# The gates of one token block placed by accumulating indirect DMAs instead of by matmuls

### What is the reference?

```python
D_MODEL, SEQ = 2048, 512
N_KEYS, N_EXPERTS = 128, 128 * 128
PEER_HEADS, PEER_TOPK, PEER_TOK_BLOCK = 8, 16, 128

def peer_ffn(xn, w_pq, sub_keys, u, v):
    B, S, D = xn.shape
    T = B * S
    xt = xn.reshape(T, D)
    q = (xt @ w_pq).reshape(T, PEER_HEADS, 2, PEER_HALF)
    s = jnp.einsum('thcd,hcnd->thcn', q, sub_keys,
                   preferred_element_type=jnp.float32)
    s1, i1 = lax.top_k(s[:, :, 0], PEER_TOPK)
    s2, i2 = lax.top_k(s[:, :, 1], PEER_TOPK)
    cand = (s1[..., :, None] + s2[..., None, :]).reshape(T, PEER_HEADS, PEER_TOPK * PEER_TOPK)
    cidx = (i1[..., :, None] * N_KEYS + i2[..., None, :]).reshape(T, PEER_HEADS, PEER_TOPK * PEER_TOPK)
    top_s, pos = lax.top_k(cand, PEER_TOPK)
    idx = jnp.take_along_axis(cidx, pos, axis=-1)
    g = jax.nn.softmax(top_s, axis=-1).astype(xn.dtype)
    n_blk = T // PEER_TOK_BLOCK
    E = PEER_HEADS * PEER_TOPK

    def block(args):
        xb, ib, gb = args
        ub = u[ib]
        h = jax.nn.gelu(jnp.einsum('ted,td->te', ub, xb), approximate=False)
        vb = v[ib]
        return jnp.einsum('te,ted->td', gb * h, vb)

    out = lax.map(block, (xt.reshape(n_blk, PEER_TOK_BLOCK, D),
                          idx.reshape(n_blk, PEER_TOK_BLOCK, E),
                          g.reshape(n_blk, PEER_TOK_BLOCK, E)))
    return out.reshape(B, S, D)

def setup_inputs(seed: int = 0) -> dict:
    key = jax.random.key(seed)
    ks = jax.random.split(key, 14)
    f32 = jnp.float32
    nrm = lambda k, shape, scale: jax.random.normal(k, shape, f32) * scale
    return {
        "x": jax.random.normal(ks[0], (BATCH, SEQ, D_MODEL), f32),
        "attn_norm_g": 1.0 + nrm(ks[1], (DEPTH, D_MODEL), 0.02),
        "w_in": nrm(ks[2], (DEPTH, D_MODEL, D_IN), D_MODEL ** -0.5),
        "b_forget": 3.0 + nrm(ks[3], (DEPTH, N_FOX_HEADS), 0.5),
        "q_norm_g": 1.0 + nrm(ks[4], (DEPTH, HEAD_DIM), 0.02),
        "k_norm_g": 1.0 + nrm(ks[5], (DEPTH, HEAD_DIM), 0.02),
        "w_out": nrm(ks[6], (DEPTH, D_MIX, D_MODEL), D_MIX ** -0.5),
        "ffn_norm_g": 1.0 + nrm(ks[7], (DEPTH, D_MODEL), 0.02),
        "w_peer_q": nrm(ks[8], (DEPTH, D_MODEL, PEER_HEADS * PEER_DKEY), D_MODEL ** -0.5),
        "peer_sub_keys": nrm(ks[9], (DEPTH, PEER_HEADS, 2, N_KEYS, PEER_HALF), PEER_HALF ** -0.5),
        "peer_u": nrm(ks[10], (DEPTH, N_EXPERTS, D_MODEL), D_MODEL ** -0.5),
        "peer_v": nrm(ks[11], (DEPTH, N_EXPERTS, D_MODEL), PEER_HEADS ** -0.5),
    }

def reference(...):
    h = x + hybrid_mixer(rmsnorm(x, attn_norm_g), ...)
    return h + peer_ffn(rmsnorm(h, ffn_norm_g), ...)
```

### What does the change do?

The gates of token block 0 are no longer built by matmuls: 64 batches (blocks 1 and 2) remain, and they start at unit 32 instead of unit 16. The gate array in DRAM is zeroed for block 0 by 32 transfers of 256 KB in the first half of the program. VectorE computes for each token and slot the cell's number, and GpSimd issues 128 indirect DMAs, each adding 128 values of 4 bytes to cells of that array, behind the pair gathers in its instruction stream: none behind the first three, one or two behind the rest of the first 32, two or three behind the last 16. Ahead of every sixteenth it waits for all earlier ones to land. The units at which the pair dots stand move: 32 of 48 now stand in units 9 to 31, up to two in a unit, and 16 in units 33 to 51.

```diff
-GATE_FROM = 16
+GATE_BLOCKS = (1, 2)
+BATCHES = 32 * len(GATE_BLOCKS)
+GATE_FROM = 32
 GATE_STEP = 2
-GATE_UNITS = DB * 32 // GATE_STEP
+GATE_UNITS = BATCHES // GATE_STEP
 GATE_PARTS = (2, 5)
 LOOK_ORDER = (2, 0, 1, 3)
-LOOK_AT = {1: GATE_FROM, 3: GATE_FROM + 38}
-TURN_AT = (13, GATE_FROM + 12, GATE_FROM + 28)
-PAIR_TURN = GATE_FROM + 40
+LOOK_AT = {0: 8, 1: 24, 3: 56}
+TURN_AT = (29, 31)
+PAIR_TURN = GATE_FROM + 24
 GM = 6
 SLOTS = PH * TOPK
 PN = SLOTS // PQ
-ACT_ROWS = [_b for _b in range(0, (TD - PT - PB) // 4, 2 * GATE_STEP)]
+ACT_ROWS = [_b for _b in range(0, BATCHES - (PT + PB) // 4, 2 * GATE_STEP)]
 assert GATE_STEP == 2
 QB = P // PB
 NB = SLOTS // QB
-DOT_UNITS = sorted([8, 9, 11, 12, 13, 14, 15] + list(range(20, 39)) + list(range(21, 38, 3)) +
-                   list(range(40, 52)) + list(range(42, 52, 3)))
-assert len(DOT_UNITS) == PN + NB and DOT_UNITS[PN - 1] == 38 and DOT_UNITS[PN] == 40
-assert GATE_FROM == 16 and UT % 16 == 0 and FULL == UT // GT and PAIR_TURN < GATE_FROM + (SLOTS - PB - PT) // 4 + 32
+DOT_UNITS = sorted([9, 11] + list(range(12, 24)) + [12, 14, 15, 17, 18, 20, 21, 23] + [24, 26] +
+                   2 * list(range(28, 32)) + [_k for _k in range(33, 52) if _k not in (36, 41, 46)])
+assert len(DOT_UNITS) == PN + NB and DOT_UNITS[PN - 1] == 31 and DOT_UNITS[PN] == 33
+assert UT % 16 == 0 and PAIR_TURN + 3 <= GATE_FROM + (BATCHES - (PB + PT) // 4) // GATE_STEP + 1
+FILL = P // GT * GRP * GT
...
+        where = at(12336, P).bitcast(U32)
+        pb_idx = at(12464, NB).bitcast(U32)
+        pb_dots = at(12464 + NB, NB)
+        expert_u = at(0, P).bitcast(U32)
+        expert_m = at(P, P).bitcast(U32)
+        partial = at(2 * P, P)
...
+        gate_cells = gate_dram.rearrange("g p c (n o) -> (g p c n) o", o=1)
...
+            def zero_gates(g):
+
+                sp.dma_start(gate_groups[g][:, 0:FILL], zeros).then_inc(gates_zeroed, 16)
+
+            sp.wait_ge(const_base, 1)
             for n in (1, 2):
                 load(sp, n, w_in[n - 1])
             with sp.Fori(0, (N_OUT - 3) // 2) as i:
                 for k in (3, 4):
                     load(sp, k, w_in[i * 2 + k - 1], i, 2)
+                zero_gates(i)
...
+                zero_gates(i + (N_OUT - 3) // 2)
...
-                for q in range(NGC):
+                for q in range(BATCHES // 8):
                     if k == GATE_FROM + 1 + (8 * q + 7) // GATE_STEP:
                         sp.wait_ge(gate_out, 8 * q + 8 + len(GATE_BANKS))
-                        sp.dma_start(gate_chunks[q], gate_piece.rearrange("p (g n) -> p g n", g=NGRP)
+                        sp.dma_start(gate_chunks[GATE_BLOCKS[0] * P // GT + q], gate_piece.rearrange("p (g n) -> p g n", g=NGRP)
                                      ).then_inc(gate_stored, 16)
...
-            sp.wait_ge(gate_stored, 16 * NGC + 16)
+            sp.wait_ge(gate_stored, 16 * (BATCHES // 8) + 16)
+            sp.wait_ge(scattered, 16 * SLOTS)
...
+            def scatter_gate(j):
+
+                if j == 0:
+                    pool.wait_ge(gates_zeroed, 16 * NGRP)
+                    pool.wait_ge(placed, 1)
+                    pool.wait_ge(gwt_done, 1)
+                elif j % TOPK == 0:
+                    pool.wait_ge(scattered, 16 * j)
+                nc.gpsimd.indirect_dma_start(
+                    out=gate_cells, out_offset=bass.IndirectOffsetOnAxis(ap=where[:, j:j + 1], axis=0),
+                    in_=best[:, 0].rearrange("p h k -> p (h k)")[:, j:j + 1], in_offset=None,
+                    compute_op=ALU.add).then_inc(scattered, 16)
+
+            behind = [0] * 3 + [1 + (_j % 3 == 0) for _j in range(3, PN)] + [2 + _j % 2 for _j in range(NB - 1)]
+            behind.append(SLOTS - sum(behind))
+            assert len(behind) == PN + NB and behind[-1] > 0
             for j in range(PN + NB):
                 if j >= 2:
                     pool.wait_ge(pair_used, j - 1)
                     out=pair_rows[j % 2], out_offset=None, in_=u_rows,
                     in_offset=bass.IndirectOffsetOnAxis(ap=mine, axis=0)
                 ).then_inc(pair_gathered[j % 2], 16)
-
-            pool.wait_ge(gate_stored, 16 * NGC + 16)
+                for slot in range(sum(behind[:j]), sum(behind[:j + 1])):
+                    scatter_gate(slot)
+
+            pool.wait_ge(scattered, 16 * SLOTS)
+            pool.wait_ge(gate_stored, 16 * (BATCHES // 8) + 16)
...
-                if t == DB:
-                    dve.wait_ge(slots_turned, 1)
...
+            def place():
+
+                nc.vector.tensor_copy(expert_u, slots[0][:, 0, :]).then_inc(place_step, 1)
+                nc.vector.tensor_scalar(partial, slots[0][:, 1, :], float(NGC * GRP * GT), place_of[:],
+                                        ALU.mult, ALU.add).then_inc(place_step, 1)
+                dve.wait_ge(place_step, 4)
+                nc.vector.tensor_scalar(expert_m, expert_u, GRP - 1, None, ALU.bitwise_and).then_inc(place_step, 1)
+                nc.vector.scalar_tensor_tensor(out=partial, in0=slots[0][:, 0, :], scalar=float(P * NGC * GT),
+                                               in1=partial, op0=ALU.mult, op1=ALU.add).then_inc(place_step, 1)
+                dve.wait_ge(place_step, 6)
+                nc.vector.scalar_tensor_tensor(out=where, in0=expert_m, scalar=float(GT - P * NGC * GT),
+                                               in1=partial, op0=ALU.mult, op1=ALU.add).then_inc(placed, 1)
...
+            nc.vector.tensor_scalar(quarter[:, 1:2], quarter[:, 0:1], 5, None,
+                                    ALU.logical_shift_right).then_inc(place_step, 1)
+            dve.wait_ge(place_step, 1)
+            nc.vector.scalar_tensor_tensor(out=place_of[:], in0=quarter[:, 1:2], scalar=float(GRP * GT - GT),
+                                           in1=token_of[:], op0=ALU.mult, op1=ALU.add).then_inc(place_step, 1)
...
-            for k in range(8, GATE_FROM):
-                lo(N_PRO + k + 1)
-                if k < 12:
-                    lookup(0, (k - 8) // 2, (k - 8) % 2)
-                if k == TURN_AT[0]:
-                    take_slots(0)
-                for j, at_unit in enumerate(DOT_UNITS):
-                    if at_unit == k:
-                        pair_dot(j)
-            hot(0)
-            hot(1)
-            for k in range(GATE_FROM, N_PROUNITS):
+            for k in range(8, N_PROUNITS):
                 ahead = GATE_STEP * (k - GATE_FROM) + 2
                 lo(N_PRO + k + 1)
-                if ahead < DB * 32:
+                if 0 <= ahead < BATCHES:
                     hot(ahead)
-                for t in (1, DB):
+                for t in LOOK_AT:
                     if LOOK_AT[t] <= k < LOOK_AT[t] + 4:
                         lookup(t, (k - LOOK_AT[t]) // 2, (k - LOOK_AT[t]) % 2)
+                if k == LOOK_AT[0] + 3:
+                    place()
                 for j, at_unit in enumerate(DOT_UNITS):
                     if at_unit == k:
                         pair_dot(j)
                     nc.vector.memset(p_h[P // 2:P - PT], 1.0).then_inc(side_one, 1)
                 if k == DOT_UNITS[-1] + 3:
                     pair_weights()
-                if ahead + 1 < DB * 32:
-                    hot(ahead + 1)
-                for t in range(1, DB):
-                    if k == TURN_AT[t]:
-                        take_slots(t)
+                for n, at_unit in enumerate(TURN_AT):
+                    if at_unit == k:
+                        take_slots(n)
                 if k == PAIR_TURN:
                     take_pair()
+                if 0 <= ahead + 1 < BATCHES:
+                    hot(ahead + 1)
...
-            def turn_slots(t):
-
+            def turn_slots(n):
+
+                t = GATE_BLOCKS[n]
                 pe.wait_ge(slots_done, 4 * LOOK_ORDER.index(t) + 4)
-                if t:
-                    pe.wait_ge(slotT_done, t)
+                if n:
+                    pe.wait_ge(slotT_done, n)
...
             for k in range(GATE_FROM):
-                if k == TURN_AT[0]:
-                    turn_slots(0)
+                for n, at_unit in enumerate(TURN_AT):
+                    if k == at_unit:
+                        turn_slots(n)
...
-            turn_iters = [(TURN_AT[t] - GATE_FROM) // 4 for t in (1, 2)]
-            with pe.Fori(0, turn_iters[0]) as i:
-                gate_units(i)
-            turn_slots(1)
-            with pe.Fori(turn_iters[0], turn_iters[1]) as i:
-                gate_units(i)
-            turn_slots(2)
-            with pe.Fori(turn_iters[1], (PAIR_TURN - GATE_FROM) // 4) as i:
+            with pe.Fori(0, (PAIR_TURN - GATE_FROM) // 4) as i:
                 gate_units(i)
             turn_pair()
             with pe.Fori((PAIR_TURN - GATE_FROM) // 4, GATE_UNITS // 4) as i:
                 gate_units(i)
             for k in range(GATE_FROM + GATE_UNITS, N_PROUNITS):
                 gemm(pe, N_PRO + k, M_PRO + k, width=UT)
-            pe.wait_ge(gate_out, DB * 32 + len(GATE_BANKS))
```

(31 more changed lines are left out.)

### What did one profiled run look like?

How to read it: one execution, slowest core, us unless ns; L and a number is a source line. 1 busy time by engine, 2 the same in 40 slices (tenths; PEclk the granted TensorE clock), 3 DMA queues, 4 the chain that set the end, 5 groups by cost and what they waited for, 6 DMA issues and landing times. The chain is left out here.

```text
span 3235.6 us, 40909 instructions
## 1 busy us (share of the span) xinstructions
PE 3205.5 (99%) x16666; PEld 2808.9 (87%) x16666; DVE 2229.6 (69%) x2637; ACT 1115.4 (34%) x1156; POOL 944.2 (29%) x425
## 2 busy tenths in 40 slices
PE   8999999999999999999999999999999999999999
PEld 6887777888878899999999899889889988888887
DVE  3016665112037898888875898888888888888887
ACT  4123333444242134655643232232223233222221
POOL 4433333233333321111101233233323321223222
PEclk9999999999999999999999999999999999999999
DMA  3222222122333246899867999889989998898988
GB/s 144 94 102 78 78 75 80 67 74 109 126 124 117 91 171 248 302 324 332 321 225 294 343 346 349 331 330 357 350 321 343 356 340 305 317 338 340 344 321 312
DMA packets 171380, 778.11 MB, mean 240 GB/s; under 512 B 14064, under 2 KB 80752, under 8 KB 86384
## 3 DMA queue, kind: packets, MB, share of 16 engines
q1 hardware_dynamic: 127488, 457.77, 38.7%
q0 software_dynamic: 43776, 318.79, 26.2%
HBM read 731.10 MB, written 44.34 MB: 240 GB/s over the span
## 5 line engine op out<-in xcount | busy, mean ns | idle before, releaser
L405 ACT ACTIVATE wh<-raw 128x2048 fp32r<-128x2048 f32 x343 | 656.3, 1913 | 1057.3 <-PE bank L452 867.7
L425 PE MATMUL bank<-xh,wh 128*128 128x336 f32 (+1 forms) x2928 | 1004.4, 343 | 0.0
L427 PE MATMUL bank<-xh,wl 128*128 128x336 f32 (+1 forms) x2928 | 990.4, 338 | 0.0
L426 PE MATMUL bank<-xl,wh 128*128 128x336 f32 (+1 forms) x2928 | 988.5, 338 | 0.0
L1142 DVE TENSOR_TENSOR wl<-raw,wh 128x2048 fp32r<-128x2048 f32 x252 | 576.6, 2288 | 205.9 <-ACT wh L405 205.4
L411 POOL TENSOR_TENSOR wl<-raw,wh 128x2048 fp32r<-128x2048 f32 x92 | 424.5, 4614 | 722.7 <-ACT wh L405 722.5
L426 PEld LDWEIGHTS bank<-xl,wh 128*128 128x128 f32 x2928 | 550.8, 188 | 35.3 <-issue 1.9
L425 PEld LDWEIGHTS bank<-xh,wh 128*128 128x128 f32 x2928 | 550.4, 188 | 35.1 <-issue 1.9
L427 PEld LDWEIGHTS bank<-xh,wl 128*128 128x128 f32 x2928 | 549.7, 188 | 35.0
L450 PE MATMUL bank<-wh,xh 128*128 128x512 f32 x1328 | 517.4, 390 | 0.3 <-DVE wl L1142 0.3
L452 PE MATMUL bank<-wh,xl 128*128 128x512 f32 x1328 | 517.0, 389 | 0.0
(11 more groups left out here) (209 smaller groups left out, 2740.6 us busy)
## 6 DMA issues: line engine op xcount, KB each, us to landing
raw<-in_u SPq DMA_DIRECT2D x128, 1024.0 KB
raw<-in_v SPq DMA_DIRECT2D x128, 1024.0 KB
raw<-in_w_in SPq DMA_DIRECT2D x56, 1024.0 KB
gate_scratch<-arena SPq DMA_DIRECT2D x12, 2048.0 KB
arena<-gate_scratch SPq DMA_DIRECT2D x32, 768.0 KB, 9.2
raw<-in_w_out SPq DMA_DIRECT2D x16, 1024.0 KB
raw<-in_w_pq SPq DMA_DIRECT2D x16, 1024.0 KB
act_scratch<-arena SPq DMA_DIRECT2D x68, 168.0 KB
```

Of the source, the lines that this page charges most:

```text
L405: nc.scalar.activation(wh[s][:], raw[s][:], ACT.Copy).then_inc(hi_done, 1)
L425: nc.tensor.matmul(dst, w_h[:, c], xh[:, c, 0:width], start=(c == 0), stop=False)
L426: nc.tensor.matmul(dst, w_h[:, c], xl[:, c, 0:width], start=False, stop=False)
L427: last = nc.tensor.matmul(dst, w_l[:, c], xh[:, c, 0:width], start=False, stop=(c == KC - 1))
```

### What were the times without the change?

| of the profiled execution | before |
|---|---|
| time, median of three runs | 3232.72 us |
| the profiled execution's span | 3235.6 us |
| TensorE busy (PE), share of span | 3205.5 us (99%) |
| VectorE busy (DVE) | 2229.6 us (69%) |
| ScalarE busy (ACT) | 1115.4 us (34%) |
| GpSimd busy (POOL) | 944.2 us (29%) |
| DMA share in tenths, slices 1 to 40 of 80.9 us | 3222222122333246899867999889989998898988 |
| moved by DMA | 778.11 MB, mean 240 GB/s |
| gate matmuls (line 1996) | 101.5 us busy |
| pair dots' line 1510, idle until their gather came | 20.6 us, in 10 places |

### Did it help?

The kernel now needs 0.73% more time.

The changed kernel takes 3256.04 us (median of four runs, 3254.43 to 3256.18), the kernel before 3232.10 us beside it: a ratio of 1.0073, 95% interval 1.0058 to 1.0087. It is slower by about 24 us. The profiled execution's span is 3254.4 us.

The account below looks back on a forecast made before the run. The prediction took TensorE to set the time in the stretch touched. Its terms, 28 - 14 - 7 - 1, gave about 6 us gained: 3226 us, range 3203 to 3249.

Parts of the forecast that it names:

- What goes away: Gates in the prologue: 32 of 96 gate batches leave TensorE, at about 0.9 us each, some 28 us gained.
- my sum: Whole kernel: 28 us gained, less 14 for late gathers, 7 for scatters and 1 for zeroing, about 6 us gained.
- The zeroing: First third of the kernel: DMA share there mostly 0.1 to 0.3, so zeroing the gates costs 0 to 2 us.
- The bottleneck's mechanism: Units 12 to 23: two buffers allow a dot per 5.7 us, 4.4 wanted; VectorE blocks the next weight split.
- I estimate 10 to 18 us of that: Units 12 to 31: VectorE standing before late gathers, with the next weight split behind it, costs 10 to 18 us.
- 9 and 2.3: One gather buffer's turn: about 9 us from issue until a waiting dot starts, then a dot of 2.3 us.
- The scatters, 5 to 10 us in my sum: GpSimd's queue: 128 small scatters, 0.94 to 2.74 us each, between the gathers; its time mostly free; 5 to 10 us lost.
- The fear of bandwidth: Units 12 to 31: loads, gathers and stores of 55.8 MB in 147 us ask 380 GB/s, over the 334 reached.
- The way to the other side: Scatters' 16,384 tiny writes hold the queue, every second gather late: 40 us lost for 28, 3245 us; slower overall 0.33.

### Why was the prediction wrong?

The main cause: the change puts 30 pair dots (VectorE's dot products on the gathered rows) into units 12 to 31 of the prologue, which held 20 before, and 16 of these units are shorter without their gates (7.36 us for 9.17); a gather into one of only two buffers cannot come back that fast. VectorE waits for the rows (70.7 us, 20.6 before), the next weight's low part stands behind it, TensorE idles, and behind waits of 4.2 to 6.4 us it runs at a lower clock for a while. A third gather buffer alone brought the changed kernel from 3256.0 to 3228.7 us; without the scatters it brought it from 3248.6 to 3204.0. Leaving out the scatters alone took off only 7.5 us.

- What goes away was rightly sized. I had some 28 us for 32 gate batches; 16 units at 7.36 us instead of 9.17 are 29.0 us. With three buffers and no scatters the kernel took 3204.0 us, 30 us under the kernel before (3234.5 us beside it). What had the wrong size was the loss against it: the prologue's stalls, time beyond that pace, rose from 5.5 to 59.1 us, 53.6 more, where my sum had 22.
- The zeroing (0 to 2 us given) cost nothing that the trace shows: the prologue's first unit ends at 1152.4 us, before 1152.8.
- The bottleneck's mechanism was named: two buffers allow one dot in some 5.7 us, the new places want one in 4.4, and VectorE would stand before a late gather with the next weight behind it. The step that failed is its size, "I estimate 10 to 18 us of that". The numbers in front of it give more: 30 dots at 5.7 us are 171 us, for units that take 147. Counted where the dots stand they give more still: 20 dots are 114 us for the 88 of units 12 to 23, and 8 dots 46 us for the 29 of units 28 to 31, 26 and 16 us too many. Without the scatters the stalls were 33.7 us in units 13 to 25 and 12.5 in units 26 to 32. The packed places cost 35.9 us (3248.6 us with them, 3212.6 with the dots at their old places, both without scatters).
- Two things made it larger than that arithmetic. In the densest stretch of the changed kernel the pace was 6.3 us a dot, not 5.7: a buffer's turn, from one dot to the next, took 12.5 us on average, where I had 9 and 2.3. And a waiting TensorE can cost more than its wait: behind a wait of 4.2 us the granted clock fell to 0.50 (1.2 GHz), matmuls started 0.28 us apart for 0.153, and the unit lost another 1.9 us. TensorE's waits in the prologue add up to 37.8 us, the lost time to 59.1. The Trainium skill has this in "TensorE: Matmul & The Clock Gate", section "HAM oscillation — how this bites in real kernels": a matmul stream that stops for transfers again and again pays for part of its matmuls at half clock. The trace agrees for the waits of 4.2 to 6.4 us, with those numbers; behind single waits of 1.5 to 1.95 us the clock stayed at 1.00.
- Even at their old places the dots stall on shorter units: with the scatters left out and the dots at their old places the kernel gained 19 us, not 29, and its stalls were 15.9 us. I had counted no such term.
- The scatters, 5 to 10 us in my sum, made 7.5 us as a net figure, and that is luck in part. They cost 25.9 us where the dots stand at their old places (3238.5 us with them, 3212.6 without) and 24.8 us with a third buffer (3228.7 and 3204.0). In the measured kernel the gathers are late already, and most of the scatters' delay hides in that.
- The fear of bandwidth was wrong. I set 380 GB/s asked against 334 reached; with three buffers and no scatters the units up to 23 ran at 364 GB/s, with TensorE at full clock and hardly waiting. In the changed kernel the DMA engines moved only 271 GB/s there, because gathers were issued late.
- The way to the other side that I named, late gathers and 40 us lost for 28 gained, had the direction and came nearer in size: 53.6 us were lost for 29.0. But it laid the lateness to tiny writes that hold the queue, and the gathers landed no later for them: 8.5 us from issue in the median with the scatters, 8.9 without. The runs lay the larger part to the places of the dots and the number of buffers, and the scatters' part to the time that GpSimd issues them, or waits for them, ahead of a gather.

### What carries over to other kernels?

Before moving consumers of a transfer closer together, divide the whole turn of one buffer (end of use, issue, landing, place in the consumer's order, use) by the number of buffers, and multiply the difference to the wanted pace by the number of transfers: here 12.5 us by two against 4.4, for 20 dots. Count it burst by burst, not as an average over the whole stretch. When TensorE's own work in a unit shrinks, everything that was hidden behind that unit must be checked at the new pace. DMA engines that are not full beside a consumer that waits for them are a sign to try more transfers under way before fewer bytes: here, without the scatters, a third buffer brought 44.6 us and half the bytes 14.1.

### What was not expected of the hardware?

- A small indirect transfer cost GpSimd at least as much as a large one: the 128 scatters of 128 x 4 bytes took 1.55 us at least and 2.07 us on average, the pair gathers of 1 MB 1.00 and 1.66 us. What they move is nearly nothing; the price is GpSimd's time ahead of the next gather.
- The same scatter instruction lasts 1.57 us in most places and 2.3 to 3.5 us in others, once 6.49. Each of the long ones has VectorE at work beside it for 1 us or more (the one at 1430.65 took 3.50 us, beside a dot from 1430.40 to 1432.69), but so have some short ones (the one at 1560.05 took 1.57 us, beside a low part all the time). The cause is open.
- Half the bytes shortened a gather's landing by only a fifth, 8.9 to 7.1 us.
